# First tile of the second output projection moved into the last SSD steps, and the base counts split between two engines

## What was changed

Four things are edited.

- The SSD stage's base counts: TensorE raises two (`w_lo`, `p_ev`), GpSimd raises seven at once and the other 43 behind its first two memsets.
- The fourth weight tile of group 0 (`weights_high(0, 3)`, `weights_low(0, 3)`) is rounded right behind the third, ahead of the step sizes' exponentials; the second `finish` of group 0 stays where it was.
- In the last group the queue SP fetches the first tile of the next stage (4 transfers of 256 KB) and its sums at step 5, ahead of the last sample state; ScalarE takes the roots in step 7, and VectorE scales the tile behind step 7. The tile lies where the last four tiles of the high weights come later.
- The waits for the landing of the gated values and sums are handed to the next stage, which makes them ahead of its second tile's loads.

```diff
@@ phase_retention
-                    next_tile.unfinished += [(g_out[i], n), (ss_out[i], n)]
-                next_tile.unfinished += [(state_out[1], STEPS // 2)]
+                    next_tile.unfinished += [(g_out[i], 16 * n), (ss_out[i], 16 * n)]
+                next_tile.unfinished += [(state_out[1], 16 * STEPS // 2)]
@@ phase_ssd
+        own_counts = ("w_lo", "p_ev")
+        early_counts = ("raw1", "p_mm", "w_hi", "raw0", "pre", "first", "fin")
@@ phase_ssd, sync, group
                             for k in range(3 * c, min(3 * c + 3, KI)):
                                 weights.load(sp, k)
+                            if c == NCH - 3:
+                                n = 16 * (NCH // 2 * (SG - 1) + 1) + B
+                                sp.wait_ge(q["g_out0"], n)
+                                sp.wait_ge(q["ss_out0"], n)
+                                next_tile.load(sp)
                         if c + 2 < NCH or more:
                             load_state(g + (c + 2) // NCH, (c + 2) % NCH, 8 * g + c + 1)
@@ phase_ssd, sync, end
-                    sp.wait_ge(q[f"g_out{i}"], n)
-                    sp.wait_ge(q[f"ss_out{i}"], n)
+                    next_tile.unfinished += [(q[f"g_out{i}"], n), (q[f"ss_out{i}"], n)]
@@ phase_ssd, tensor
-                for n in names:
+                for n in own_counts:
                     pe.sem_inc(q[n], B)
@@ phase_ssd, scalar, group
                             conv_rows_out(c - 1)
+                            if c == NCH - 1:
+                                nc.scalar.preload_act_table_set("natural_log_exp_and_others")
+                                next_tile.roots(act)
@@ phase_ssd, scalar
                 weights_high(0, 2)
+                weights_high(0, 3)
                 softplus(0)
                 for S in range(EARLY, NU):
                     if S == EARLY + 1:
                         evacuate(0, S, 0)
                         softplus(1)
                         tanh(0, 1, 0)
-                        weights_high(0, 3)
@@ phase_ssd, gpsimd
+                for n in early_counts:
+                    pool.sem_inc(q[n], B)
 ...
                 for s in range(2):
                     nc.gpsimd.memset(mid[:, s, 0:TAP - 1], 0.0).then_inc(zeroed, 1)
+                for n in names:
+                    if n not in own_counts + early_counts:
+                        pool.sem_inc(q[n], B)
@@ phase_ssd, vector, group
+                    if not more:
+                        next_tile.scale_all(dve)
                     sample_state(g, NCH - 1)
@@ phase_ssd, vector
+                next_tile.constants(dve)
                 weights_low(0, 1)
 ...
                 taps(0, 1, 0)
+                weights_low(0, 3)
                 step_sizes()
                 for S in range(EARLY, NU):
-                    if S == EARLY:
-                        finish(0, 0, 0)
+                    if S in (EARLY, EARLY + 2):
+                        finish(0, (S - EARLY) // 2, 0)
                         continue
@@ first_tile_of
+        if before_it is None:
+            sb(c, tag + "room_w", [P, (KI - 4) * D], F32)
+            gr, ri = sb(c, tag + "gr0", [P, 1, KI, P], F32), sb(c, tag + "ri0", [P, 1, NG, P], F32)
@@ phase_mix, scalar
                         for k in range(KI - late, KI):
+                            if k == KI - 4 and not in_place:
+                                act.wait_ge(lo_done, PARTS)
                             weights.high(act, k)
@@ program
                 phase_mix(nc, sb, ps, sem, "p4", A, whi, wlo, SG, ...
-                          y=tokens(O["y_prompt"], O["y_sample"]), weights=weights, late=LATE4)
+                          y=tokens(O["y_prompt"], O["y_sample"]), first=next_tile, weights=weights, late=LATE4)
```

More of the change, by code:

```diff
@@ L1283, in _, with phase_ssd @@
                 gate_samples(RH - 1)
-def phase_ssd(nc, sb, ps, sem, A, O, block0, xn_dram, params, rows_dram, dtail, lnb, etot, etot_s, g_dram, ss_dram, weights, stale):
+def phase_ssd(nc, sb, ps, sem, A, O, block0, xn_dram, params, rows_dram, dtail, lnb, etot, etot_s, g_dram, ss_dram, weights, next_tile, stale):
     W = SHG * SHD
@@ L2435, in split_weights @@
     parts.load_gain, parts.load, parts.high, parts.low = load_gain, load, high, low
-    parts.low_done, parts.sems = low_done, w_in + [hn_in, high_done, low_done]
+    parts.low_done, parts.sems = low_done, w_in[KI - 4:] + [hn_in, high_done, low_done]
     return parts
@@ L2503, with first_tile_of @@
     pass
-def first_tile_of(nc, sb, tag, before_it, NG, scale, eps, eps_g, g_dram, ss_dram):
+def first_tile_of(nc, sb, tag, NG, scale, eps, eps_g, g_dram, ss_dram, before_it=None):
     PARTS, KP = 4, KI // 4
@@ L2510, in first_tile_of @@
     with ExitStack() as c:
[L2511 to L2514, removed]
+        if before_it is None:
+            sb(c, tag + "room_w", [P, (KI - 4) * D], F32)
+            gr, ri = sb(c, tag + "gr0", [P, 1, KI, P], F32), sb(c, tag + "ri0", [P, 1, NG, P], F32)
+        else:
+            sb(c, tag + "room_h", [P, before_it], F32)
+            ri = sb(c, tag + "ri", [P, 2, NG, P], F32)
+            sb(c, tag + "room_stacked", [P, D], F32)
+            gr = sb(c, tag + "gr", [P, 2, KI, P], F32)
     g_in = [nc.alloc_semaphore(name=f"{tag}g_in0{i}") for i in range(PARTS)]
@@ L2564, in phase_mix @@
         h, gB = sb(ctx, tag + "h", [P, 2, D], F32), sb(ctx, tag + "gB", [P, D], F32)
-        if first is not None:
+        in_place = first is not None and first.before_it is not None
+        if in_place:
             sb(ctx, tag + "room", [P, first.before_it - 3 * D], F32)
@@ L2595, in phase_mix, with g_of @@
                                    "turned", "xT_done", "paired", "copied", "summed"))
+        def g_of(t):
+            return first.gr[:, 0, :, :] if first is not None and t == 0 else gr[:, t % 2, :, :]
         def part(t, i):
@@ L2643, in _ @@
                         for done, n in first.unfinished:
-                            dma_wait(sp, done, n)
+                            sp.wait_ge(done, n)
                     if t == 1 or first is None:
@@ L2757, in high @@
                     v = (slice(None), t % 2, ks(i), slice(0, rows[t]))
-                    nc.scalar.activation(ghi[v], gr[v], ACT.Copy).then_inc(hi_done, 1)
+                    nc.scalar.activation(ghi[v], g_of(t)[:, ks(i), 0:rows[t]], ACT.Copy).then_inc(hi_done, 1)
                 act.wait_ge(ready, 2)
@@ L2815, in low @@
                     dst = ghi[:, t % 2, ks(i), NS:P] if t == SAMPLE else glo[v]
-                    nc.vector.tensor_tensor(dst, gr[v], ghi[v], ALU.subtract).then_inc(lo_done, 1)
+                    nc.vector.tensor_tensor(dst, g_of(t)[:, ks(i), 0:rows[t]], ghi[v], ALU.subtract).then_inc(lo_done, 1)
                 if first is None:
@@ L2916, in program @@
             weights = split_weights(nc, sem, "w2", A["ret_w_out"][0, :, :], A["ret_head_norm"][0, :], hn, raw, whi, wlo)
-            next_tile = first_tile_of(nc, sb, "p2", 1536 + first_loads.words - 4 * (2 * NK + 2 * NV) * P, RH, 4.0 / RDV,
-                                      eps, eps_g, g1_dram, ss1_dram)
+            next_tile = first_tile_of(nc, sb, "p2", RH, 4.0 / RDV, eps, eps_g, g1_dram, ss1_dram,
+                                      before_it=1536 + first_loads.words - 4 * (2 * NK + 2 * NV) * P)
             phase_retention(nc, sb, ps, sem, A, O, qk_dram, vg_dram, g1_dram, ss1_dram, weights, whi[:, KI - 2:KI, :],
@@ L2940, in program @@
             zw = (2 + 2 * (SHG * SHD // P)) * CINW
+            next_tile = first_tile_of(nc, sb, "p4", SG, 1.0 / (INNER // SG), eps, eps_g, g2_dram, ss2_dram)
             with ExitStack() as c:
@@ L2950, in program @@
                     sb(c1, "room_rest", [P, 2 * KD * T + 6 * KD * P + 3 * CINW + zw - 2 * KI * D], F32)
-                    phase_ssd(nc, sb, ps, sem, A, O, block0, xn_dram, params, rows_dram, *steps, g2_dram, ss2_dram, weights, before)
+                    phase_ssd(nc, sb, ps, sem, A, O, block0, xn_dram, params, rows_dram, *steps, g2_dram, ss2_dram, weights, next_tile, before)
                 release(before)
```

## What the kernel has to compute

```python
def trunk(x, ...):
    # layer 0: h = x + retention(rmsnorm(x)) ; layer 1: h = h + ssd(rmsnorm(h))
    return rmsnorm(h, final_norm), ...

def ssd_layer_full(h, s0, conv0, w_in, conv_w, conv_b, dt_bias, a_log, d_skip, gate_norm, w_out):
    proj = h @ w_in                                   # 1024 -> 6176
    ...                                               # conv of 4 taps, silu, chunked recurrence (8 chunks of 128)
    g = y * jax.nn.silu(z)                            # 2048 channels in 8 groups of 256
    g = _rms(g.reshape(b, L, SSM_GROUPS, SSM_DINNER // SSM_GROUPS)).reshape(b, L, SSM_DINNER)
    g = (g * gate_norm.astype(jnp.float32)).astype(h.dtype)
    return g @ w_out, s_new, new_conv                 # 2048 -> 1024
```

## Where the time went without the edit

| what | value |
|---|---|
| median time, 3 runs | 2162.48 us |
| the profiled execution's own time | 2174.62 us |
| its span | 2172.8 us |
| mean granted clock | 0.97 of full speed |
| TensorE (PE) busy | 2051.2 us, 94% |
| VectorE (DVE) busy | 1309.6 us, 60% |
| ScalarE (ACT) busy | 889.5 us, 41% |
| GpSimd (POOL) busy | 390.5 us, 18% |

### Its profile

How to read it: one execution, slowest core, us unless ns; L and a number is a source line. 1 busy time by engine, 2 the same in 40 slices (tenths; PEclk the granted TensorE clock), 3 DMA queues, 4 the chain that set the end, 5 groups by cost and what they waited for, 6 DMA issues and landing times. The chain is left out here.

```text
span 2172.8 us, 40782 instructions
## 1 busy us (share of the span) xinstructions
PE 2051.2 (94%) x14070; PEld 1893.0 (87%) x14070; DVE 1309.6 (60%) x1929; ACT 889.5 (41%) x1947; POOL 390.5 (18%) x558
## 2 busy tenths in 40 slices
PE   6999999999899988999789999999999999977998
PEld 6999999999677776788689999999999999965887
DVE  7755899766455675323244758575757676675322
ACT  7322121332344454322344545454545555465431
POOL 0200000000222220000001434343434333340000
PEclk9999999999999998999899999999999999988999
DMA  4433333334678896334512333332333333275341
GB/s 132 141 100 101 100 93 108 114 98 128 212 255 285 266 324 215 101 116 138 156 26 74 83 83 91 82 94 74 92 85 86 88 79 87 73 233 147 112 135 39
DMA packets 387154, 274.12 MB, mean 126 GB/s; under 512 B 117714, under 2 KB 342706, under 8 KB 386922
## 3 DMA queue, kind: packets, MB, share of 16 engines
q1 hardware_dynamic: 338806, 242.77, 38.2%
q10 hardware_dynamic: 48144, 28.76, 4.4%
HBM read 184.59 MB, written 86.88 MB: 125 GB/s over the span
## 5 line engine op out<-in xcount | busy, mean ns | idle before, releaser
L1572 PE MATMUL p3acc_ps<-xn2hi,p3whi 128*128 128x272 f32 x1536 | 463.1, 302 | 16.4 <-issue 10.1
L1572 PE MATMUL p3acc_ps<-xn2lo,p3whi 128*128 128x272 f32 x1536 | 447.5, 291 | 0.0
L1572 PE MATMUL p3acc_ps<-xn2hi,p3wlo 128*128 128x272 f32 x1536 | 447.4, 291 | 0.0
L269 PE MATMUL p1ps<-x1hi,w1hi 128*128 128x272 f32 x1288 | 372.3, 289 | 3.1 <-issue 2.6
L269 PE MATMUL p1ps<-x1hi,w1lo 128*128 128x272 f32 x1288 | 372.1, 289 | 0.0
L269 PE MATMUL p1ps<-x1lo,w1hi 128*128 128x272 f32 x1288 | 371.1, 288 | 0.0
L1572 PEld LDWEIGHTS p3acc_ps<-xn2hi,p3whi 128*128 128x128 f32 x1536 | 294.3, 192 | 17.9 <-issue 17.3
L1572 PEld LDWEIGHTS p3acc_ps<-xn2lo,p3whi 128*128 128x128 f32 x1536 | 294.5, 192 | 0.2
L1572 PEld LDWEIGHTS p3acc_ps<-xn2hi,p3wlo 128*128 128x128 f32 x1536 | 293.9, 191 | 0.0
L269 PEld LDWEIGHTS p1ps<-x1hi,w1hi 128*128 128x128 f32 x1288 | 242.6, 188 | 3.5 <-issue 3.5
L269 PEld LDWEIGHTS p1ps<-x1hi,w1lo 128*128 128x128 f32 x1288 | 243.0, 189 | 0.0
(11 more groups left out here) (327 smaller groups left out, 4386.8 us busy)
## 6 DMA issues: line engine op xcount, KB each, us to landing
w1raw<-in_ret_w_in SPq DMA_DIRECT2D x48, 512.0 KB, 5.0
p3raw<-in_ssm_w_in SPq DMA_DIRECT2D x48, 512.0 KB, 4.5
ret_vg<-y1out SPq DMA_DIRECT2D x32, 512.0 KB, 3.2
r_vg<-ret_vg SPq DMA_DIRECT2D x32, 512.0 KB, 5.5
r_sin<-in_state_ret SPq DMA_DIRECT2D x32, 512.0 KB, 6.7
out_ret_sample<-r_sout ACTq DMA_DIRECT2D x32, 512.0 KB, 6.7
s_cr<-sums SPq DMA_DIRECT2D x64, 256.0 KB, 3.4
ret_qk<-y1out SPq DMA_DIRECT2D x16, 512.0 KB, 3.7
```

The costliest lines, as they stand in the source:

```text
L269: last = nc.tensor.matmul(bank[:, 2 * at + i, 0:HB], w[s][:, idx, k, :], x[:, idx, k, i * HB:(i + 1) * HB], start=(k == 0 and j == 0), sto ...
L1572: last = nc.tensor.matmul(pr_ps[:, n % 2, 0:TB], wt[:, j % 2, k, :], x[:, k, b * TB:(b + 1) * TB], start=(k == 0 and i == 0), stop=(k == K ...
```

## On the chip

Run time stayed within half a per cent, down by 0.29%.

| | before | after |
|---|---|---|
| median time | 2168.9 us (20 runs, 2160.92 to 2173.92) | 2162.04 us (20 runs, 2156.78 to 2173.47) |
| the profiled execution's own time | 2174.62 us | 2161.48 us |
| its span | 2172.8 us | 2159.7 us |
| TensorE idle within the span | 121.6 us | 112.6 us |

The ratio of the times is 0.9971, with a 95% interval of 0.996 to 0.9982: 6.3 us faster, between 3.9 and 8.7; the two medians of the table differ by 6.9. The change was faster, by less than half of the 15.6 us that were forecast. The kernel before, at 2162.48 us over its first three runs, was at 2168.9 us over twenty.

The account below looks back on a forecast made before the run. TensorE, busy 94% of the span, was taken to bound the kernel. Gains of 6.5 (start), 2.6 (fourth weight tile) and 6.5 us (projection: 9 less 2.5) sum to 15.6, from 2162.5 to 2147 us, range 2141 to 2156.

Parts of the forecast that it names:

- TensorE starts about 7 us sooner, as it raises 2 semaphores and not 52: Start of the SSD stage: with 2 of 52 increments left to TensorE, at 0.15 us each, it starts about 7 us sooner.
- The rival: SSD start: GpSimd counts at three times TensorE's cost, first evacuation some 6 us later; about 2167 us; no chance of its own.
- 6.5 us of that stay: Start of the SSD stage: first results can be evacuated 6 us sooner, at about 1063.5; 6.5 us taken off.
- 2.6 us off the wait for the fourth weight tile: SSD stage: of TensorE's 6.2 us wait, 2.6 us go; it resumes at about 1122.4 and not 1125.0.
- 9 us off the way to the first projection matmul: Output projection's start: of 10.6 us behind the sums' load, some 1.7 us stay, so 9 us could go.
- 2.5 us given back for a later end of the SSD stage: End of the SSD stage: tile's load ahead of the last sample state, roots and scaling in the last steps; costs 2.5 us.
- The starting point, 2162.5 us: Time of the whole kernel before the change, from which the forecast gain of 15.6 us was taken off.

## Review

### Why the prediction was wrong

The forecast was 2147 us, 15.6 us faster; the change brought 6.3 us (3.9 to 8.7) and the kernel took 2162.04 us. The main cause is that half of what was taken out, some 10 of 19 us, came back as new waits and as work that now stood in the way. Taken out: about 7 us of counting at the start of the SSD stage, 2 to 3 us of the wait for the fourth weight tile of the stage, and 9.7 us between the last SSD matmul and the first projection matmul. Given back: 4.6 us at the start and 5 to 6 us in the last SSD step.

- **TensorE starts about 7 us sooner, as it raises 2 semaphores and not 52: right.** Counted from ScalarE's last copy of the stage before, the copy of the SSD stage's first result moved from 15.5 us to between 8.0 and 8.4. The rival, GpSimd raising its counts so slowly that the first copy comes late, didn't happen.
- **6.5 us of that stay: wrong, 2.5 to 2.9 us stayed at the third result.** This is the first step that failed. The forecast followed the counts and the copies, but not the transposes of the convolution rows, which need the identity. Its load had landed in time before; with the stage 7 us ahead, TensorE stood 3.0 us for it and then ran at a granted clock of 0.63, so the transposes took 3.0 us and not 2.2. With rows and identity loaded ahead of a 1.1 MB block, and nothing else altered in the changed kernel, the wait fell to 0.5 us, the third result came 4.5 us sooner, and the kernel was 11.5 us faster than the one before (6.7 to 16.1).
- **2.6 us off the wait for the fourth weight tile: right.** TensorE's 6.2 us of waiting became 3.7, now for the copy of an earlier result, as forecast. From the third result to the first one on that tile, the 13th, it took 51.5 us before and 48.4 and 49.4 in two traces after.
- **9 us off the way to the first projection matmul: right.** It fell from 13.2 to 3.5 us, in both traces.
- **2.5 us given back for a later end of the SSD stage: mis-sized, it was 5 to 6 us.** This is the second step that failed. The forecast had named the tile's load ahead of the last sample state, and the roots and scaling in the last steps, but not how they meet. The end of the last step, from ScalarE's copy of the sum of squares of step 5 to the stage's last pair of matmuls, took 10.1 us before, and 15.2 and 16.1 after. Two chains ran beside each other: TensorE waited 4.5 us for the state behind the 1.5 MB of tile and sums, and ScalarE waited 3.6 us for an earlier store of the convolution rows and then did 4.8 us of table load and roots. With the state loaded first and the roots put ahead of that wait, the end took 12.8 us. With the state first, but roots and scaling further back, it took 16.7 us, though the state was there: ScalarE again waited 3.7 us for the store, and roots and stores then held back its last square. So ScalarE's wait for the store and its roots, one behind the other, lengthen the end even where the state is there. VectorE's scaling was at most 0.9 us of it in the changed kernel, and nothing with the roots ahead. How the 2.4 us between 15.2 and 12.8 divide between the state and the roots stays open.
- **The starting point, 2162.5 us: too low.** It was the median of three runs; over twenty the kernel before takes 2168.9 us. With it, the same 15.6 us would have given 2153 us. The range that I gave left no room for this.

The sum from the means of the two traces is 2.7 + 2.6 + 9.7 - 5.6, some 9.4 us, above the 6.3 us of the timed runs (3.9 to 8.7). The kernel with only the edits at the start of the SSD stage was 4.1 us faster (0.9 to 7.6) and the one with only the early first tile 5.6 us (2.0 to 9.3), so the halves add up within their intervals, which are wide. What lies between 9.4 and 6.3 us stays open: there is one trace of the kernel before, and the five steps of the last group ahead of its end took from 31.8 to 34.6 us from trace to trace. The kernel before took 32.3 us for them and the kernel with only the start edited 34.6, with the same code there.

### What to carry to other kernels

When a stage is made to start sooner, list the loads that its first steps need and ask of each whether it lands in the time that is left; here the load of one small matrix behind a large block took back 4.6 of 7 us, and moving it ahead brought 4.5 of them back at that point. The kernel was then 11.5 us faster than before (6.7 to 16.1) and not 6.3 (3.9 to 8.7). When the next stage's first fetch is moved into the tail of the last one, small late transfers of the tail, loads and stores alike, go behind it: issue what the tail still needs first, and put the added work of an engine into a wait that it has anyhow. Work that hides a gap of 10 us on one side may cost 5 on the other, so price the tail as carefully as the gap. No run joined the two repairs, the small load ahead and the state and roots ahead.

### What the runs showed of the hardware

- Raising a semaphore isn't free on TensorE's queue. With 50 of 52 increments taken away, the first result came 7.2 to 7.7 us sooner in six traces: 0.14 to 0.15 us each.
- GpSimd's 50 increments, beside its two memsets, were never seen to hold anything up: in the changed kernel as before, the first copy started 0.1 us behind the last matmul of its unit.
- After standing still for 2.9 us, TensorE, which had run at the full clock, was granted 0.63 of it over the next 3 us; without the stop the same 32 transposes ran at the full clock and took 2.16 us and not 3.03. Even then the clock fell right behind them, to 0.62 on average over 4.5 us.
